# Reordering two stages of a three-layer block: the even layer's convolution beside its latent projection, and finer gate products beside a gated recurrence

## The diff under test

In the first block:
- the lower bounds' inputs load earlier, the query projection is issued ahead of the lower bounds' arithmetic, and the query and value projections are copied out by ScalarE alone
- the first two weight chunks of each direction's decay projection are fetched ahead; the logarithm of the decays is taken in two halves of the heads, the keys are transposed before it is waited for, and ScalarE copies those transposes
- the gate weights come as 24 tiles of 128 columns into two slots with a signal each, not 12 chunks of 256 into one; a tile's product is issued in four pieces, not two, and the recurrence yields twice as often; the modulation takes one step for two gate pieces

In the even layer:
- the constants of the convolution load ahead of the norm, on their own signal; the convolution's columns are projected first
- the latent columns are projected inside the section of two streams, with one or two tap steps of the convolution after each of its 12 products (18 of the 31 steps), copied out by ScalarE alone
- the tap diagonals are made two tap steps ahead of their use; fewer turns are given to the convolution later on

```diff
+            by_scalar = lambda i: "s"
+            dense(core, hT, KT, SEQ, I["w_in"], OFF_Q, D,
+                  lambda e, ct, t0, n, ps: copy(core, e, qT[:, ct, t0:t0 + n], ps), transposed=True, who=by_scalar,
+                  early=early)
             with core.scope() as sb2:
                 lower_bounds(core, I, sb2, bounds)
...
+            decay_weights = prefetch(core, KT, I["w_in"], decay_columns(0), D)
             dve.wait_ge(spilled.sem, spilled.n)
+            act.wait_ge(step.sem, step.n)
             yield True
...
-                log_decays(core, I, hT, bounds, z, k, d)
+                keys_ready = log_decays(core, I, hT, bounds, z, k, d, decay_weights)
+                if d == 0:
+                    decay_weights = prefetch(core, KT, I["w_in"], decay_columns(1), D)
...
-                            if i % 2:
-                                yield True
+                            yield True
...
 def gate_products(core, I, hT, w, out, kept):
...
+    load(0)
+    load(1)
+    for n, (j, _, ct) in enumerate(tiles):
+        for k0 in range(0, KT, PIECE):
+            yield True
+            if k0 == 0:
+                pe.wait_ge(landed[n % 2].sem, 16 * (n // 2 + 1))
+                if n:
+                    pe.wait_ge(copied.sem, at + n)
+            for k in range(k0, k0 + PIECE):
+                ins = pe.matmul(bank[:, :], slots[n % 2][:, k, :], hT[:, k, :], start=k == 0, stop=k == KT - 1)
+        ins.then_inc(summed.sem, summed.one())
+        if n + 2 < len(tiles):
+            load(n + 2)
...
+def beside_recurrence(gates, conditions):
+
+    more = [True, True]
+    while any(more):
+        for _ in range(2):
+            if more[0]:
+                more[0] = next(gates, 0)
                 yield True
...
+        more[1] = more[1] and next(conditions, 0)
...
+            if k % 4 == 1:
+                diagonals(*blocks[0])
             if k % 4 == 3:
                 on_tensor(*blocks.pop(0))
             yield True
...
         with core.beside(4) as other:
-            weave(latent_inputs(core, I, C, um, kv, qT, kTt), convolution(other))
+            line = convolution(other)
+            project(line)
...
+            weave(latent_inputs(core, I, C, um, kv, qT, kTt), line)
...
+        def project(line):
...
+            wide = iter([c for c in (2, 1) for _ in range(NX)])
+
+            def between():
+                for _ in range(next(wide)):
+                    next(line, 0)
+
+            dense(core, hT, KT, ALLTOK, I["ev_w_in_2"][0], 0, MLA_IN,
+                  lambda e, tt, col, n, ps: copy(core, e, um[:, tt, col:col + n], ps), who=lambda i: "s",
+                  early=early_um, between=between)
```

More of the change, by code:

```diff
@@ L400, in dense, with transposes @@
              lambda c: last[c], lambda c: first[c], ready, early, between)
-def transposes(core, jobs, ident, who=None):
+def transposes(core, jobs, ident, who=None, ready=False):
     def fill(pe, i, bank):
@@ L421, in take @@
         return copy(core, eng, dst, src)
-    products(core, len(jobs), fill, take, who or turns)
+    products(core, len(jobs), fill, take, who or turns, ready=ready)
 def rstd_of(core, ss, n, eps):
@@ L1029, in merge_groups, with decay_columns, log_decays @@
               lambda e, ct, t0, n, ps: copy(core, e, ya[:, ct, t0:t0 + n], ps), transposed=True, early=early)
-def log_decays(core, I, hT, bounds, z, k, d):
+def decay_columns(d):
+    return OFF_ZB if d else OFF_ZF
+def log_decays(core, I, hT, bounds, z, k, d, early):
     nc = core.nc
-    dve, act = nc.vector, nc.scalar
+    dve = nc.vector
     step = core.step
     W = core.ring[0].shape[2]
-    for c in range(0, D, W):
+    for j, c in enumerate(range(0, D, W)):
         s = slice(c, c + W)
-        dense(core, hT, KT, SEQ, I["w_in"], (OFF_ZB if d else OFF_ZF) + c, W,
-              lambda e, tt, col, n, ps: e.activation(z[:, tt, s], ps, ACT.Sigmoid), who=lambda i: "s")
+        dense(core, hT, KT, SEQ, I["w_in"], decay_columns(d) + c, W,
+              lambda e, tt, col, n, ps: e.activation(z[:, tt, s], ps, ACT.Sigmoid), who=lambda i: "s", early=early[j:j + 1])
         dve.wait_ge(core.emptied_s.sem, core.emptied_s.n)
@@ L1047, in log_decays @@
         dve.tensor_scalar(k[:, :, s], z[:, :, s], -1.0, 1.0, ALU.mult, ALU.add).then_inc(step.sem, step.one())
-    act.wait_ge(step.sem, step.n)
-    act.activation(z[:, :, :], z[:, :, :], ACT.Ln).then_inc(step.sem, step.one())
+    return step.n
 def lower_bounds(core, I, sb, bounds):
@@ L1057, in lower_bounds @@
     top = sb("top", [P, 2, D])
[L1058 to L1061, removed]
+    dve.wait_ge(core.landed.sem, core.landed.n)
     dve.tensor_tensor(top[:, :, :], bounds[:, :, 0], bounds[:, :, 1], ALU.max).then_inc(step.sem, step.one())
@@ L1105, in gated_recurrence @@
             core.load(lower[:, :, :], dram(I["masks"], 0, [[P, P], [4 * P * P, 2], [1, P]]))
+            for d, src in enumerate((I["lb_fwd"], I["lb_bwd"])):
+                for j in range(2):
+                    load_rows(core, bounds[:, d, j, :], src, j * D, D)
+            by_scalar = lambda i: "s"
+            dense(core, hT, KT, SEQ, I["w_in"], OFF_Q, D,
+                  lambda e, ct, t0, n, ps: copy(core, e, qT[:, ct, t0:t0 + n], ps), transposed=True, who=by_scalar,
+                  early=early)
             with core.scope() as sb2:
                 lower_bounds(core, I, sb2, bounds)
[L1108 to L1111, removed]
+                dense(core, hT, KT, SEQ, I["w_in"], OFF_I, D,
+                      lambda e, tt, col, n, ps: copy(core, e, v[:, tt, col:col + n], ps), who=by_scalar)
+            decay_weights = prefetch(core, KT, I["w_in"], decay_columns(0), D)
             dve.wait_ge(spilled.sem, spilled.n)
+            act.wait_ge(step.sem, step.n)
             yield True
@@ L1117, in gated_recurrence, with logarithms @@
                 edge = CH - 1 if d == 0 else 0
-                log_decays(core, I, hT, bounds, z, k, d)
+                keys_ready = log_decays(core, I, hT, bounds, z, k, d, decay_weights)
+                if d == 0:
+                    decay_weights = prefetch(core, KT, I["w_in"], decay_columns(1), D)
+                def logarithms(h0):
+                    half = z[:, :, h0 * P:(h0 + HB) * P]
+                    act.wait_ge(step.sem, keys_ready)
+                    act.activation(half, half, ACT.Ln).then_inc(step.sem, step.one())
+                    return step.n
                 for h0 in range(0, HH, HB):
@@ L1125, in gated_recurrence @@
                         hc = h0 * P
+                        if h0 == 0:
+                            logs_ready = logarithms(0)
+                        pe.wait_ge(step.sem, keys_ready)
                         transposes(core, [(kt[:, hh, :], [k[:, t, hc + hh * P:hc + hh * P + P] for t in range(NT)])
-                                          for hh in range(HB)], C["ident"])
+                                          for hh in range(HB)], C["ident"], lambda i: "s", ready=True)
+                        pe.wait_ge(step.sem, logs_ready)
                         def fill(pe, i, bank):
@@ L1139, in gated_recurrence @@
                         products(core, HB, fill, take, lambda i: "s", ready=True)
+                        if h0 == 0:
+                            logs_ready = logarithms(HB)
+                        yield True
                         yield True
@@ L1249, in gate_products @@
     sp, pe, act = nc.sync, nc.tensor, nc.scalar
-    landed, copied = core.weights[1], core.emptied_s
+    landed, copied = (core.weights[1], Signal(nc, "gate_weights_landed_odd")), core.emptied_s
     summed, stored = Signal(nc, "gate_summed"), Signal(nc, "gate_stored")
-    W, DEEP = 2 * P, KT // 2
+    PIECE = 2
     bank = core.bank[1]
@@ L1257, in gate_products @@
     at = copied.n
-    chunks = [(j, off, c) for j, off in enumerate((OFF_GB, OFF_ZGB, OFF_ZGA)) for c in range(0, D, W)]
-    n = 0
-    for j, off, c in chunks:
-        if n:
[L1262 to L1265, removed]
-                yield True
[L1267 to L1280, removed]
@@ L1281, in gate_products, with load @@
-    sp.wait_ge(stored.sem, stored.n)
+    tiles = [(j, off, ct) for j, off in enumerate((OFF_GB, OFF_ZGB, OFF_ZGA)) for ct in range(KT)]
+    slots = [w[:, :, i * P:i * P + P] for i in range(2)]
+    def load(n):
+        if n >= 2:
+            sp.wait_ge(summed.sem, n - 1)
+        _, off, ct = tiles[n]
+        here = landed[n % 2]
+        weight_load(slots[n % 2], I["w_in"], KT, off + ct * P, P)(sp).then_inc(here.sem, here.sixteen())
+    load(0)
+    load(1)
+    for n, (j, _, ct) in enumerate(tiles):
+        for k0 in range(0, KT, PIECE):
+            yield True
+            if k0 == 0:
[7 more added lines that the diff above has]
+            load(n + 2)
+        act.wait_ge(summed.sem, n + 1)
+        if n:
+            act.wait_ge(stored.sem, 16 * n)
+        act.copy(out[:, :], bank[:, :]).then_inc(copied.sem, copied.one())
+        sp.wait_ge(copied.sem, at + n + 1)
```

(75 more changed lines are left out.)

## The computation

```python
# first block: the recurrence, its gates and merge gates
f = lb + (1 - lb) * sigmoid(z_f)                     # log_decays: log f and k = 1 - f, forward and backward
S_t = diag(f_t) S_{t-1} + k_t v_t^T;  o_t = S_t^T q_t  # chunks of 32 tokens, 8 heads, both directions
y_b = (rms_norm(o_fwd + o_bwd) * silu(g_b)) @ w_proj_b
merged = sigmoid(zgate_a) * y_a + sigmoid(zgate_b) * y_b
# beside it: mod = silu(c) @ ada_w + ada_b           # modulation of both later layers
# even layer
u = h @ ev_w_in                                      # 672 latent columns, then 1024 for the convolution
a, gate = split(u[..., 672:])
conv = silu(layer_norm(depthwise_conv(a * sigmoid(gate), dw_w) + dw_b))   # 31 taps, 512 channels
q, k, v = mla_qkv(u[..., :672])                      # norms, two dense layers, head norms, rope
y = concat([attention(q, k, v), conv]) @ ev_w_out
```

## Where the time went without the edit

| | |
|---|---|
| time, median of 3 (lowest to highest) | 4187.07 us (4181.71 to 4189.62) |
| the profiled execution: time, span | 4190.27 us, 4188.5 us |
| TensorE (PE) busy in the span | 3467.6 us (83%) |
| VectorE (DVE) busy | 1189.2 us (28%) |
| ScalarE (ACT) busy | 634.1 us (15%) |
| mean granted TensorE clock | 0.903 |

### Profiler output for the unedited kernel

How to read it: one execution, slowest core, us unless ns; L and a number is a source line. 1 busy time by engine, 2 the same in 40 slices (tenths; PEclk the granted TensorE clock), 3 DMA queues, 4 the chain that set the end, 5 groups by cost and what they waited for, 6 DMA issues and landing times. The chain is left out here.

```text
span 4188.5 us, 51180 instructions
## 1 busy us (share of the span) xinstructions
PE 3467.6 (83%) x21652; PEld 2008.3 (48%) x21652; DVE 1189.2 (28%) x2276; ACT 634.1 (15%) x1178; POOL 324.1 (8%) x463
## 2 busy tenths in 40 slices
PE   7999888888978887489599999698767799777766
PEld 3766376555533453268533333356666537332222
DVE  2314402313322118864410000124344235300000
ACT  1105001001120102231110000122211013110000
POOL 0000000000000000000101111103544000010000
PEclk9999899989978998799699999798767799899999
DMA  3111222442451010010589999511100302489999
GB/s 130 61 60 33 84 81 77 143 131 92 149 215 62 27 41 24 0 31 21 188 316 396 394 395 395 176 46 26 22 12 15 119 21 68 160 323 403 403 401 359
DMA packets 263928, 638.54 MB, mean 152 GB/s; under 512 B 63876, under 2 KB 114772, under 8 KB 256406
## 3 DMA queue, kind: packets, MB, share of 16 engines
q1 hardware_dynamic: 253654, 612.20, 39.3%
q0 software_dynamic: 10048, 23.07, 2.4%
HBM read 594.18 MB, written 41.05 MB: 152 GB/s over the span
## 5 line engine op out<-in xcount | busy, mean ns | idle before, releaser
L385 PE MATMUL bank<-weights_l,hT_l 128*128 128x256 f32 (+3 forms) x1552 | 475.8, 473 | 23.8 <-DMA weights_l<-in_w_in 19.4
L385 PEld LDWEIGHTS bank<-weights_l,hT_l 128*128 128x128 f32 (+1 forms) x1552 | 334.1, 221 | 163.1 <-issue 97.1
L1779 PE MATMUL bank<-expert_weights_l,expert_tokensT_l 128*32 128x512 f32 x3072 | 338.1, 596 | 12.9 <-DMA expert_weights_l<-in_moe_w 10.9
L1984 PE MATMUL bank<-expert_weights_l,expert_tokensT_l 128*64 128x512 f32 x1024 | 239.8, 615 | 82.4 <-DMA expert_weights_l<-in_moe_w 81.3
L380 PE MATMUL bank<-hT_l,weights_l 128*128 128x512 f32 (+1 forms) x832 | 289.7, 510 | 17.3 <-DVE qT_l L316 11.9
L1272 PE MATMUL bank<-hT_l,gate_weights_r 128*128 128x512 f32 x384 | 215.5, 714 | 23.0 <-DMA gate_weights_r<-in_w_in 22.9
L380 PEld LDWEIGHTS bank<-hT_l,weights_l 128*128 128x128 f32 x832 | 160.8, 194 | 144.4 <-issue 129.5
L1779 PEld LDWEIGHTS bank<-expert_weights_l,expert_tokensT_l 128*32 128x32 f32 x3072 | 109.8, 110 | 227.6 <-issue 226.5
L1653 POOL DMA_INDIRECT expert_rows_l<-normed_rows,row_numbers_l x16 | 15.4, 960 | 2509.1 <-DMA row_numbers_l<-selected_rows 2504.8
L1984 PEld LDWEIGHTS bank<-expert_weights_l,expert_tokensT_l 128*64 128x64 f32 x1024 | 79.2, 140 | 232.5 <-issue 176.7
L1814 PE MATMUL bank<-expert_weights_l,rows 128*32 128x512 f32 x1536 | 167.9, 592 | 0.9 <-ACT rows L1854 0.9
(11 more groups left out here) (494 smaller groups left out, 4708.6 us busy)
## 6 DMA issues: line engine op xcount, KB each, us to landing
expert_weights_l<-in_moe_w SPq DMA_DIRECT2D x192, 2048.0 KB, 25.2
ada_weights_r<-in_ada_w SPq DMA_DIRECT2D x48, 1024.0 KB, 5.1
weights_l<-in_w_in SPq DMA_DIRECT2D x9, 2048.0 KB, 7.8
weights_l<-in_w_in SPq DMA_DIRECT2D x15, 1024.0 KB, 5.3
gate_weights_r<-in_w_in SPq DMA_DIRECT2D x12, 1024.0 KB, 6.3
weights_l<-in_od_w_in SPq DMA_DIRECT2D x7, 1024.0 KB, 5.5
gate<-gate_rows_r SPq DMA_DIRECT2D x24, 256.0 KB, 2.5
weights_l<-in_ev_w_in SPq DMA_DIRECT2D x3, 2048.0 KB, 10.7
```

What stands on the lines that cost most here:

```text
L385: ins = pe.matmul(bank[r:r + x.shape[1], :n], x, w_sb[:, k, :n], start=k == 0, stop=k == kt - 1)
L1779: return pe.matmul(bank[q * STRIP:(q + 1) * STRIP, :], xs[:, k, e, g * STRIP:(g + 1) * STRIP], w[:, j, h * HALF:(h + 1) * HALF], start=k = ...
L1984: ins = pe.matmul(bank[h * S:h * S + S, :], rows(k), ring[r][:, k % DEEP, h * HALF:(h + 1) * HALF], start=k == 0, stop=k == KT - 1)
```

## Forecast, written ahead of the run

TensorE was taken to set the pace in both stages, its idle time being what could be won. First block 66 us less and even layer 26 us less sum to 92 us, giving 4095 us, range 4055 to 4140.

## Timing with the edit

New time over old: 0.9773, so faster.

| | before | after |
|---|---|---|
| time, median of 4 (lowest to highest), us | 4188.34 (4181.71 to 4191.23) | 4091.51 (4087.32 to 4099.35) |
| ratio to before, 95% interval | | 0.9773 [0.9753, 0.9793] |
| span of the profiled execution, us | 4188.5 | 4085.6 |
| TensorE busy, us (matmuls) | 3467.6 (21652) | 3426.8 (21652) |
| mean granted TensorE clock | 0.903 | 0.916 |

The kernel is 96.8 us faster, 2.3%, and the forecast of 4095 us lies 3.5 us from the median. The same 21652 matmuls are 40.8 us less busy, and the other 62.1 us of the 102.9 by which the span fell are TensorE's idle time.

What follows compares the result with a forecast made beforehand.

Steps and rivals of the forecast that it cites:

- the wait for the keys behind the logarithm: First block: the shorter wait for the logarithm was to give perhaps 4 us.
- The waits ahead of the projections: First block: TensorE's waits of 11.91 us for query copies, 9.58 and 9.86 for decay weights; nearly all 31 us should go.
- the later opening of the modulation: First block: load, SiLU and transpose fall into the recurrence, not the decay-weight wait; part of 9 us back.
- 20 us of weight waits: First block's gate products: two slots let a tile load while the other is used, saving 20 of 22.9 us.
- 20 us of clock: Recurrence: half-length pieces, twice as often, hold the clock up; 20 us, put as half of what 0.86 costs over 430.
- 9 us given back: First block: modulation's opening falls into the recurrence and more side-stream work is left after it; 9 us lost.
- shorter pieces hold the clock up: Recurrence: gate pieces half as long, twice as often, spread the load evenly and hold TensorE's clock up more often; 20 us.
- The rival that was named: Recurrence: small pieces drop the clock to half rate, 58 us; conditions and tail 30; about 4200 us; slower had 0.04.
- 26 us forecast: Even layer: 18 of 31 tap steps move beside the latent projection, stream waits shrink, constants' wait goes; 26 us less.
- the half that was forecast: Even layer: waits of 23.81 us at the two streams' entry and 20.20 at their exit shrink to about half together.
- the constants' wait goes: Even layer: the wait for the convolution's constants was to vanish, within the 26 us.
- 66 us forecast for the first block: First block: waits 31, gate weights 20, logarithm 4 and clock 20 us gained, 9 us given back; 66 us less.

## Looking back

### Why the prediction was right, and where its sum was not

The forecast was 4095 us in a range of 4055 to 4140; the kernel took 4091.51 us, 96.8 us less than before. The main cause is that TensorE lost idle time and slow clock in the first block: with that block's change alone the kernel took 4109.8 us, 78.5 us of the 96.8. By runs that took single parts back, the gate products' part is worth 36.8 us (4128.3 us without it), the even layer 18.3 us, and the rest of the first block 41.7 us by subtraction. Of the 36.8 us the shorter pieces bring 21.7 (4113.2 us with long ones), by the clock, and the second slot 15.1.

That rest was not run step by step, except for the prefetch; the traces show its waits. With the gate products' part taken back, TensorE is idle for 71.1 us of the first block and not 107.0, and busy for 4.8 us less. The query wait of 11.9 us left a new one of 4.4, the two waits for decay weights of 9.6 and 9.9 us went, the wait for the keys behind the logarithm fell from 14.7 to 7.4 us (4 us were forecast), and short waits for the state from 12.9 to 5.6 us. Against that the wait for the modulation's conditions rose from 2.8 to 7.3 us, and that for the gate weights from 22.9 to 25.7.

- **The waits ahead of the projections (31 us forecast, to go by copies on ScalarE and by the prefetch).** The size was right: 11.9 and 19.4 us went, and 4.4 us came back as a wait for ScalarE's copies. The reason for the decay weights was wrong. Without the prefetch the kernel took 4097.5 us, only 6 us more, and just the backward projection waited, 6.1 us. The forward wait had come from the order in the DMA queue: it stood 28.1 us in the modulation's opening, and the decay weights were issued behind it, at 598.4 us. The prediction counted the later opening of the modulation only as a cost; by the trace it is what removed that wait, though no run moved the opening alone.
- **The gate products (20 us of weight waits and 20 us of clock forecast, against 9 us given back).** The net of 31 us was near the 36.8 measured, by other terms. The 22.9 us of weight waits went whole, and so did 12.9 us of short waits for the state on VectorE, which the sum had left out (7.3 us of them with the rest of the block, 5.6 with the short pieces). But of the idle time in the recurrences and what follows them only 6 us went (58.1 to 51.8 us): TensorE now waits 21.8 us for the modulation's weights, which still have one slot, and not 5.9 (12.3 us with long pieces in two slots), the modulation's opening costs 5.5 us, and the single output tile of the gates 4.6 us. The 9 us were undersized threefold. The clock gave more than the 20 us: nearly the same matmuls were busy 27.6 us less there (427.4 to 399.8 us), at 0.94 and 0.96 of full speed and not 0.88 and 0.89. By the prediction's own working, half of what a clock of 0.86 costs over 430 us, the term would have been 30 us and not 20.
- **That shorter pieces hold the clock up** was an expectation without a row behind it, and the run with long pieces in two slots bore it out: 4113.2 us, the clock back at 0.89 and 0.90, and TensorE busy for 639.1 us in the first block, not 610.4. That run also put back the recurrence's rarer turns, so it shows the finer weave as a whole. Over 40 us in which TensorE was busy for 39.2 us with long pieces and 40.0 us with short ones, the clock was 0.87 and 1.00. In the rows the long piece takes 3.70 us at the upper of the clock's two levels, 2.4 GHz, and 5.07 us where it starts at the lower, 1.2 GHz. Small products of 4.4 to 4.6 us stand ahead of both, so what decides between them stays open; between short pieces the small products take 1.0 or 3.1 us. The Trainium skill says in "TensorE: Matmul & The Clock Gate", section "Part 1: The HAM clock gate", that "the default state is throttled, and activity releases the throttle"; the trace agrees, in that the granted clock was 0.50 right behind a wait of 7.80 us, with the addition that small matmuls kept the engine busy by the record and the clock fell all the same.
- **That two slots save the waits** was right, but the prediction took slots and pieces as separate terms. They aren't: with short pieces and one slot the kernel took 4178.6 us, nearly the time before, since a reload then had one product of 0.97 us to hide behind, and the waits were 64.8 us. The rival that was named, small pieces leaving TensorE too thin, didn't happen (a gate product took 645 ns in the mean, not some 860); the real danger of small pieces was this one, and the second slot was in the same change.
- **The even layer (26 us forecast, 18.3 measured).** The waits at the entry and the exit of its two streams, 23.8 and 20.2 us, fell to 13.0 and 7.7 us with 3.8 us beside the first, close to the half that was forecast. The moved taps bring most of the layer's gain: with all taps behind the latent projection the kernel took 4109.1 us, with waits of 20.1 us at the exit and, at the entry, 14.2 us and 8.7 beside it. So they act on the exit most of all, and the entry wait itself is shorter without them too. What failed is the step "the constants' wait goes", which adds 4 us to the half of 44 us. The wait of 7.9 us for the tap rows became one of 4.8 us for VectorE, which clears the padded input at the same place, 4.0 us for the gated input appeared ahead of the latent projection, and the head norms on VectorE, no longer covered by tap products, are waited for 43.4 us and not 24.7 (26.1 us with all taps later). The waits of PE in the even layer after, longest in total first, show VectorE's head norms ahead of all else:

```profile
PE bank L409 <- DVE q_or_k_l L2343: 43.4, 2, 34.5
PE bank L2253 <- ACT tap_diagonals_r L2240: 14.6, 2, 13.0
PE bank L1574 <- ACT normed_l L459: 13.4, 1, 13.4
PE bank L2296 <- ACT padded_l L2308: 12.2, 1, 12.2
PE bank L2377 <- DMA latent_input_l<-modulation: 7.7, 1, 7.7
PE bank L409 <- DVE padded_l L2199: 4.8, 1, 4.8
PE bank L385 <- DVE padded_l L2216: 4.0, 1, 4.0
```

The errors of the terms ran against each other, so the sum of 92 us was nearer than its parts: 66 us forecast for the first block against 78 us, 26 us for the even layer against 18. That it came within 3.5 us of the median is luck in part.

### What to carry to other kernels

When a filler stream beside a serial chain is cut finer, ask what its reload hides behind: finer pieces can bring the last use of a buffer close to its next use, and here they lost 50.3 us with one buffer and gained 21.7 us with two. Where a wait names a DMA, look at what that queue was doing before the issue; here a wait that a prefetch was meant to remove stayed away without it, once another stream's wait stood later in program order. And a trace that shows an engine busy at a clock under 1.0 can have time to give in how its large and small matmuls are spread, without any idle time in it: here 28.7 us of matmul time in the first block.

### What the runs showed of the hardware

- Granted clock and busy time part ways: 40 us of the recurrence with TensorE busy for 39.2 us ran at 0.87 with long gate pieces, and at 1.00 (busy for 40.0 us, 248 matmuls done and not 218) with the same streams woven in pieces of half the length.
- A wait costs more than its length: behind a wait of 7.80 us for weights a piece of four 128x512 products took 3.78 us, and 1.98 us otherwise; with eleven waits of 1.72 to 7.80 us the gate products were busy for 218.6 us, against 198.7 us without them.
- Half the bytes didn't land in half the time: the gate weights took 6.3 us (median) from issue to landing as 1024 KB with 256 columns a row, and 5.4 us as 512 KB with 128 columns; over all kernels run it was 5.9 to 6.3 us and 4.5 to 5.7 us. In the changed kernel it cost nothing: no gate product waits for its weights.
